# Making every fourth low half of the gate and up weights on POOL instead of DVE

### Which function is being tuned?

```python
D_MODEL, SEQ, D_FF = 2048, 256, 5632

def _swiglu(h, w_gu, w_down):              # w_gu: 2048 x 11264, w_down: 5632 x 2048
    g, u = jnp.split(h @ w_gu, 2, axis=-1)
    return (jax.nn.silu(g) * u) @ w_down

x = x + 0.5 * _swiglu(_rms_norm(x, ffn1_norm[l]), ffn1_w_gu[l], ffn1_w_down[l])
...                                         # attention mixer
x = x + 0.5 * _swiglu(_rms_norm(x, ffn2_norm[l]), ffn2_w_gu[l], ffn2_w_down[l])
...
shift, scale, gate = jnp.split(c_act @ w_mod + b_mod, 3, axis=-1)   # second block, each layer
```

### What was edited?

In the gate and up stages the low half of every piece whose number leaves 3 on division by 4 is made by POOL with the same instruction, at the head of POOL's program, and counted by a semaphore of its own, `lo2_made`; DVE skips those pieces. PE and SP wait on the semaphore of the engine that makes the piece (`lo_ready`). POOL's first two DMA loads (`gain_load(0)`, `ctx_load(0)`) come behind these pieces in its program. The new semaphore's name is added to the list; the rest of the diff is:

```diff
@@ -317,10 +317,28 @@
             wait(act, "pieces_used", g + 1 - RING)
             act.activation(hi[:, g % RING, :], raw_piece(g), ACT.Copy).then_inc(S["hi_made"], 1)
 
-        def lo_piece(dve, g):
-            dve.wait_ge(S["hi_made"], g + 1)
-            dve.tensor_tensor(lo[:, g % RING, :], raw_piece(g), hi[:, g % RING, :].bitcast(F32),
-                              ALU.subtract).then_inc(S["lo_made"], 1)
+        def by_pool(g):
+
+            return g % 4 == 3 and any(phases[p].pieces <= g < phases[p].pieces + 32 * FC for p in ("g1", "g2"))
+
+
+        by_dve = [0]
+        for g_ in range(total[0]):
+            by_dve.append(by_dve[-1] + (not by_pool(g_)))
+
+        def lo_ready(eng, g):
+
+            if by_pool(g):
+                eng.wait_ge(S["lo2_made"], g + 1 - by_dve[g + 1])
+            else:
+                eng.wait_ge(S["lo_made"], by_dve[g + 1])
+
+        def lo_piece(eng, g, pool=False):
+            if by_pool(g) != pool:
+                return
+            eng.wait_ge(S["hi_made"], g + 1)
+            eng.tensor_tensor(lo[:, g % RING, :], raw_piece(g), hi[:, g % RING, :].bitcast(F32),
+                              ALU.subtract).then_inc(S["lo2_made" if pool else "lo_made"], 1)
 
         def mm3(pe, bank, act_hi, act_lo, slot, start, stop):
 
@@ -338,7 +356,7 @@
                 kt = 2 * u + half
                 if before:
                     before(j)
-                pe.wait_ge(S["lo_made"], p0 + j + 1)
+                lo_ready(pe, p0 + j)
                 for t in range(nt):
                     if j == 0:
                         free(t)
@@ -426,7 +444,10 @@
         def _(sp):
             def unit(g, src):
 
-                wait(sp, "lo_made", 4 * ((g - RING) // 2) + g % 2 + 3 if g >= RING else 0)
+                if g >= RING:
+                    p = 4 * ((g - RING) // 2) + g % 2
+                    lo_ready(sp, p)
+                    lo_ready(sp, p + 2)
                 sp.dma_start(raw[:, g % RING, :].rearrange("p (j n) -> p j n", j=2), src).then_inc(S[f"raw{g % RING}"], 16)
 
             def mod_load(n):
@@ -2072,6 +2093,9 @@
                     pool.wait_ge(S["sq_made"], 26 + 6 * (c - 1))
                 pool.dma_start(cst[:], ctx_v[:, :, c * CH:(c + 1) * CH]).then_inc(S["ctx_in"], 16)
 
+            for name in ("g1", "g2"):
+                for g in range(phases[name].pieces, phases[name].pieces + 32 * FC):
+                    lo_piece(pool, g, True)
             gain_load(0)
             ctx_load(0)
             for c in range(1, 4):
```

More of the change, by code:

```diff
@@ L110, in build @@
             conv_step cf_in cf_done z_made cz_done s_made pw_done yc_made na_in bias_in bias_ready
-            st_dve st_act pt_done pt_taken gs_done gs_taken x4r_in fin_in y_out gate_diag rs_made cf_sd zt_done zt_taken w_made og_in s_diag sbc_done mods_made y1_made
+            st_dve st_act pt_done pt_taken gs_done gs_taken x4r_in fin_in y_out gate_diag rs_made cf_sd zt_done zt_taken w_made og_in s_diag sbc_done mods_made y1_made lo2_made
             cf_b tmp_made y_made""".split()
```

### Where does the old version spend its time?

One profiled execution on the slowest core, in us unless ns is written; L12 is line 12 of the kernel. 1 busy time (PEld: TensorE's weight loads), 2 busy tenths in 40 slices (PEclk: granted clock), 3 DMA queues, 4 the chain that ended last, 5 costly groups with the idle time before them and its releaser, 6 DMA issues.

```text
span 3691.7 us, 40605 instructions
## 1 busy us (share of the span) xinstructions
PE 3448.2 (93%) x15258; PEld 2758.3 (75%) x15258; DVE 2341.4 (63%) x4090; ACT 1528.5 (41%) x2760; POOL 37.2 (1%) x35
## 2 busy tenths in 40 slices
PE   8999999999469999999999989998998989999788
PEld 6888878878348788887887878886676767788466
DVE  7888877755755788887775335554355346546555
ACT  5444444544245544444554222222343345323344
POOL 0000000000000000000000000000100000000100
PEclk9999999999799999999999999999698999999799
DMA  7777777766205777777774323334002245434214
GB/s 273 254 260 258 255 254 254 253 206 189 91 18 191 249 257 267 256 257 258 258 260 137 93 69 98 97 92 118 0 1 92 91 134 180 131 97 135 52 58 159
DMA packets 311015, 613.88 MB, mean 166 GB/s; under 512 B 44258, under 2 KB 48802, under 8 KB 308900
## 3 DMA queue, kind: packets, MB, share of 16 engines
q1 hardware_dynamic: 304900, 596.39, 50.5%
q0 software_dynamic: 1584, 8.39, 0.6%
q10 hardware_dynamic: 4336, 6.52, 0.5%
HBM read 604.93 MB, written 6.29 MB: 166 GB/s over the span
## 4 chain that ended last, share of the span: by engine, by line
PE 79%; DVE 10%; DMA 5%; ACT 3%; issue 2%; ACTq 0%; SPq 0%; DVEq 0%
PE acc L327 23%; PE acc L329 23%; PE acc L328 23%; DMA raw<-ffn_w_gu 4%; DVE lo L322 2%; PE acc L1981 2%; PE acc L2009 2%; ACT hi L318 1%; PE acc L1982 1%; DVE cgw L1073 1%; PE tp L1996 1%; DVE mw L1075 1%; PE tp L1946 1%; DMA raw<-w_in 1%; PE acc L1986 1%
## 5 line engine op out<-in xcount | busy, mean ns | idle before, releaser
L322 DVE TENSOR_TENSOR lo<-raw,hi 128x512 fp32r<-128x512 f32 x1808 | 1208.7, 689 | 997.3 <-ACT hi L318 991.3
L318 ACT ACTIVATE hi<-raw 128x512 fp32r<-128x512 f32 x1808 | 1117.2, 630 | 1648.3 <-PE acc L329 1350.8
L327 PE MATMUL acc<-hi,hT_hi 128*128 128x512 f32 x1760 | 695.2, 395 | 34.0 <-DVE hT_lo L1060 16.1
L327 PE MATMUL acc<-hi,h_hi 128*128 128x512 f32 x1696 | 668.6, 394 | 21.8 <-DVE lo L322 16.4
L329 PE MATMUL acc<-lo,hT_hi 128*128 128x512 f32 x1760 | 688.5, 391 | 0.0
L328 PE MATMUL acc<-hi,hT_lo 128*128 128x512 f32 x1760 | 688.4, 391 | 0.0
L329 PE MATMUL acc<-lo,h_hi 128*128 128x512 f32 x1696 | 662.3, 390 | 0.0
L328 PE MATMUL acc<-hi,h_lo 128*128 128x512 f32 x1696 | 662.1, 390 | 0.0
L327 PEld LDWEIGHTS acc<-hi,hT_hi 128*128 128x128 f32 x1760 | 332.6, 189 | 121.4 <-DVE hT_lo L1060 24.2
L327 PEld LDWEIGHTS acc<-hi,h_hi 128*128 128x128 f32 x1696 | 319.5, 188 | 102.9 <-DVE lo L322 30.7
L329 PEld LDWEIGHTS acc<-lo,hT_hi 128*128 128x128 f32 x1760 | 332.3, 189 | 70.4
(11 more groups left out here) (237 smaller groups left out, 2409.1 us busy)
## 6 DMA issues: line engine op xcount, KB each, us to landing
raw<-ffn_w_gu SPq DMA_DIRECT2D x352, 512.0 KB, 5.5
raw<-w_in SPq DMA_DIRECT2D x280, 512.0 KB, 3.8
mw<-wmt SPq DMA_DIRECT2D x192, 512.0 KB, 5.1
raw<-ffn_w_down SPq DMA_DIRECT2D x176, 512.0 KB, 5.3
raw<-w_out SPq DMA_DIRECT2D x96, 512.0 KB, 4.1
bias<-na_rpb SPq DMA_DIRECT2D x24, 256.0 KB, 5.8
x_rest<-x POOLq DMA_DIRECT2D x2, 2048.0 KB, 9.7
x<-x_rest SPq DMA_DIRECT2D x2, 2048.0 KB, 7.9
```

The source lines that it names most:

```text
L318: act.activation(hi[:, g % RING, :], raw_piece(g), ACT.Copy).then_inc(S["hi_made"], 1)
L322: dve.tensor_tensor(lo[:, g % RING, :], raw_piece(g), hi[:, g % RING, :].bitcast(F32), ALU.subtract).then_inc(S["lo_made"], 1)
L327: pe.matmul(bank, act_hi, hi[:, slot, :], start=start, stop=False)
```

### How long did it take before?

| what | value |
|---|---|
| time, median of 2 runs | 3715.31 us (3715.19 to 3715.43) |
| profiled execution, its own time | 3694.61 us |
| span of its trace | 3691.7 us |
| PE busy | 3448.2 us (93%) |
| DVE busy | 2341.4 us (63%) |
| ACT busy | 1528.5 us (41%) |
| POOL busy | 37.2 us (1%) |
| chain that ended last, share of PE | 79% |

### What did the forecast say?

PE was taken to bound the gate and up stages; three loop trips per chunk at 0.5 us, less the margin, cost 1.2 us, about 26 us over 22 chunks, giving 3740 us, range 3711 to 3788 us.

### What happened to the run time?

Change in run time: +0.63%.

After the change the kernel takes 3738.18 us (median of 34 runs) against 3714.7 us before (33 runs, beside them): a ratio of 1.0063, with a 95% interval of 1.0041 to 1.0086. It is slower by 0.6%, about 23 us. Ratios and their intervals here compare runs in the fast state alone, while medians are taken over all runs of a kernel, so that a ratio can differ a little from the quotient of two medians.

What follows compares the result with a forecast made beforehand.

Steps and rivals of the forecast that it cites:

- The step that read the collision from POOL's additions: Trace before: a DVE operation with two SBUF inputs took 1.91 us beside POOL's additions, 0.43 us after them.
- The forecast that each POOL piece costs DVE about 0.6 us net: Gate and up stages: each POOL piece can hold DVE up to 1.2 us and saves it 0.63 us, per group.
- The loop that passes DVE's lag on: Gate and up stages: SP sends the next unit only after the modulation block, so DVE's lag can reach PE.
- The sum for the loop: Three trips per chunk at 0.5 us more each, about 1.5 us, less the margin 1.2 us; about 26 us over 22 chunks.
- a margin of 0.3 us: Late in a chunk: first low half done near 420.15, PE runs dry near 420.4; some 0.3 us to spare.
- the reading that PE, busy for 437.52 of 440 us, left at most a few us to be won: In g1, PE is the bound at full clock, so at most a few us can be won, whatever DVE gives up.
- The way to the other side: DVE skips the fourth piece, starts its modulation block earlier, PE stays gapless: 3714 us; no chance of its own given.
- The other rival: POOL and DVE block each other in turn, stalls of 3 to 4 us per chunk: about 3795 us; no own chance given.

Runs made afterwards that it cites:

- idle reads of POOL: Kernel before, plus an unused POOL subtraction of 128x512 from a constant tile after every fourth piece's high half in g1 and g2: 3757.22 us, ratio 1.0132.

### Why was the prediction right, and where its steps were off?

The prediction said 3740 us with a range of 3711 to 3788 us; 3738.18 us was measured, 0.6% slower.

- The main cause: while POOL's subtraction runs, a DVE operation with two SBUF inputs stands still, and the other way round. The 176 pieces that POOL took save DVE about 0.63 us each. But a modulation block (weights for the second half of the program, which DVE multiplies and sums in two passes between its pieces, six times a chunk of 32 pieces) falls just then and takes 0.99 us longer (its two passes 1972 and 1463 ns instead of 1226 and 1221). The block ends later, SP, whose queue waits for a block's end, sends the next unit of weights later, and a chunk takes 46.19 us instead of 44.82 us. When POOL wrote its share of the low halves by memsets, which read nothing, the passes were 1227 and 1221 ns and a chunk 44.35 us.
- The step that read the collision from POOL's additions in the trace before (a DVE operation took 1.91 us beside them, 0.43 us after them) held. That the additions ran then is this line, start and duration of eight of them:

```profile
3439.48 14.84 POOL L2100 TENSOR_TENSOR bias<-bias,mask 128x768 f32<-128x768 f32 x8 [332.99 <-DMA bias<-na_rpb]
```

- In the changed kernel a pass that started 0.13 us after POOL took 2.33 instead of 1.23 us, a POOL operation that started 0.04 us after DVE took 2.32 instead of 1.29 us, and beside memsets the passes kept their length (1227 and 1221 ns). The Trainium skill has this under "Who interferes with whom" on the page SBUF — State Buffer: a DVE instruction with two SBUF inputs contends with a GpSimd instruction that reads SBUF, not with one that only writes it, and whoever issues second blocks fully. The runs agree on each part, with the numbers just given.
- The forecast that each POOL piece costs DVE about 0.6 us net, which is 4.8 us for the eight groups of four pieces in a chunk, was too much. A hold needs both engines at once, and in the two groups without a modulation block DVE mostly waits for ACT while POOL works. Per chunk the six blocks lost 5.9 us, the 24 remaining low halves about 0.5 us, and the eight skipped pieces saved 5.0 us: about 1.4 us net. DVE's busy time in 40 to 480 us says the same: 364.08 us instead of 358.74, in a stretch that held fewer pieces. That this is close to the 1.37 us that a chunk grew is chance, as the next point shows.
- The loop that passes DVE's lag on was named rightly: unit, high half (ACT), low half (DVE), modulation block, next unit (SP). With the modulation loads moved back by one unit in SP's queue, and the holds left in place, DVE was busier still (384.66 of the same 440 us), yet a chunk took 44.53 us, and the kernel 0.9974 of the time before (0.9921 to 1.0026). The hold costs time through that loop, not by filling DVE.
- The sum for the loop, three trips a chunk at 0.5 us less a margin of 0.3 us, came near by errors that nearly cancel. In a group with a modulation block the net loss of DVE was about 0.42 us (0.99 for the block, 0.06 for three low halves, less 0.63), not 0.5 us. The margin, read in one place, was not there over all chunks: the kernel before already lost 0.5 us a chunk to that loop, for with the modulation loads one unit later and nothing else it took 44.33 us a chunk instead of 44.82. So the reading that PE, busy for 437.52 of 440 us, left at most a few us to be won was off as well: 0.5 us over 22 chunks are 11 us. Three trips at 0.42 us with nothing taken off make 1.3 us; measured were 1.37 us where 1.2 us stood in the sum, 30 us over 22 chunks instead of 26. How many trips count in a chunk no run shows directly, so the closeness of the total is in part luck.
- The way to the other side, DVE starting its block earlier because it skips the fourth piece, did not come about. The block stands behind pieces 11, 15, 19, 23, 27 and 31 of a chunk, which are just pieces that POOL makes, so POOL's subtraction falls into the very block that DVE could have begun earlier.
- The other rival, POOL and DVE blocking each other in turn at 3 to 4 us a chunk, was right in that the hold goes both ways (the 2.33 and the 2.32 us above), but a chunk lost 1.37 us.

### What carries over to other kernels?

Idle time of POOL beside a busy DVE is not free room when both read SBUF: price a piece moved there as its own duration on DVE against POOL's duration as a hold on whatever DVE does at that moment, and see which operation of DVE that is. Then ask who stands behind that operation; here a load queue worked in order stood behind it, and one place in that queue was worth more than the whole change cost. Whether POOL would have cost less with another piece of each four, away from the block, no run shows. When whole times spread by more than the effect, measure a repeated unit, such as a chunk, at equal clock.

### What did the runs show of the hardware that had not been expected?

- The hold goes both ways and by order of start: which operation pays can change with a small shift. In the changed kernel the first pass paid (1972 ns against 1463), with later modulation loads the second (2232 against 1273), with idle reads of POOL the low halves (818 ns against 688).
- A POOL subtraction of 128x512 took 1.29 us alone and 1.53 us in the mean of all 176; a POOL memset of the same size 0.525 us, and neither the passes nor the low halves of DVE were longer beside it (1227 and 1221 ns, and 689 ns).
- Not every operation of DVE is held, and not only those with two SBUF inputs are. In the changed kernel two SCALAR_TENSOR_TENSOR that multiply `ub` in SBUF by `acc` in PSUM kept their length (1.40 us for both, as in the kernel before) though a POOL subtraction ran beside nearly all of them. But a TENSOR_SCALAR of 128x2 with one tensor input, which took 0.17 us in the kernel before, took 1.08 us when it started 0.23 us after a POOL subtraction, and 0.30 us when it started beside a POOL memset. What sets this operation apart, no run shows. DVE, then POOL, in the changed kernel:

```profile
56.10 1.08 DVE L1002 TENSOR_SCALAR rs<-ss 128x2 f32<-128x2 f32 x1
...
299.58 1.40 DVE L1117 SCALAR_TENSOR_TENSOR ub<-acc,rs,ub 128x512 f32<-128x512 f32 x2
```

```profile
55.87 1.29 POOL L340 TENSOR_TENSOR lo<-raw,hi 128x512 fp32r<-128x512 f32 x1 [4.24 <-ACT hi L318]
...
299.63 1.29 POOL L340 TENSOR_TENSOR lo<-raw,hi 128x512 fp32r<-128x512 f32 x1 [3.42 <-ACT hi L318]
```

- A stall of PE showed more in the waits of its weight loads (8.6 to 23.6 us in 440 us) than in the idle time of its matmuls (440 less 437.52 is 2.5 us before, 440 less 432.72 is 7.3 us after), whose ends are modelled.
